# Where a staged kernel's semaphores are cleared and raised: Pool at the borders, or SyncE inside the stages

### What is the reference?

```python
def trunk_layer(x, cx, ...):          # run twice
    u = (rmsnorm(x, g_mix) * (1 + sc1) + sh1) @ w_in      # x, and cx likewise
    p, gq, gk, gv, gg, rf, rb, aq, ak, av = split_in(u)
    mix = concatenate([pool_mixer(p), gla_output(gla_bidir(...)), latent_attention(...)]) @ w_out
    x = x + ga1 * mix
    x = x + ga2 * squared_relu_mlp(rmsnorm(x, g_mlp) * (1 + sc2) + sh2, w_up, w_down)
# then: rmsnorm; a Mamba-2 scan and a gated delta rule side by side, each through a gated
# up-projection, summed; one more out-product and one more squared-relu MLP, each with a residual
```

### Which lines change?

`Stage.block()` no longer holds Pool's clears and raises, nor the second barrier. All names of semaphores stand in a table, `STAGES`. While a stage runs, SyncE, in a new method `renew`, clears the semaphores of the stage before and allocates and raises by one those of the stage after. Four stages that had no stream for SyncE get one with `renew` alone (attn, turn, split2, and res2 of the residual stages). The one semaphore that began at 9 now begins at 1, and the waits on it count 8 less.

```diff
     def block(self):
-        for s in self.core.spent:
-            self.nc.gpsimd.sem_clear(s)
-        for s, at in zip(self.sems, self.first):
-            self.nc.gpsimd.sem_inc(s, at)
-        self.nc.all_engine_barrier(sem_only=True)
-        for s in self.core.spent:
+        assert not self.mine, (self.name, list(self.mine))
+        return self.nc.Block(no_gpsimd_drain=True)
+
+    def renew(self, eng):
+        core = self.core
+        for s in core.spent:
+            eng.sem_clear(s)
             self.nc.release_semaphore(s)
-        self.core.spent = self.sems
-        return self.nc.Block(no_gpsimd_drain=True)
+        core.spent = self.sems
+        core.at += 1
+        core.take(eng)
...
 class Core:
+    def take(self, eng):
+        self.taken = {}
+        if self.at < len(STAGES):
+            name, what = STAGES[self.at]
+            for x in what.split():
+                self.taken[x] = self.nc.alloc_semaphore(f"{name}_{x}")
+                eng.sem_inc(self.taken[x], 1)
...
     # in setup, ahead of its Block
+    c.take(nc.sync)
...
     # proj: after SyncE's first loads; out, mlp2's kind, ssm, gdn, merge alike: ahead of the ring's loads
             def _(sp):
+                st.renew(sp)
                 ring.stream(sp, name)
...
     # attn, turn, split2
+            @block.sync
+            def _(sp):
+                st.renew(sp)
```

More of the change, by code:

```diff
@@ L32 @@
 C_POOL, C_GV, C_GG, C_AQ, C_AK, C_AV = 0, 256, 512, 768, 1280, 1408
+MODS = "mod_rows_ready mod_cols_full mod_cols_read"
+VEC_SUMS = "vec_loaded0 vec_loaded1 vec_summed vec_cols_full vec_cols_read"
+ROOTS = "sums root_ready rec_ready diag_ready spread"
+NORM = f"{ROOTS} scaled rounded split"
+PROJ = f"wr_loaded full read qk_read r_done qk_read_dve row_set wr_split vectors_made {VEC_SUMS} {NORM}"
+GLA = """loads cleared logits exps la_ready b_full b_ready diff ee level_ready a_full a_read own_full own_read step decays kd_ready
+         kdt_full kdt_read s_full s_ready o_full o_read o_sq o_root gated pool_loads wp_loads qk_loads wp_cleared means moved mixed
+         pooled qk_squared qk_summed qk_root"""
+ATTN = "k_ready turned rounded split v_ready scored maxed exped p_turned pT_first pT_rest o_full o_read inverted"
+TURN, OUT = "turned placed split", "read squared added cleared"
+MLP = f"{NORM} squared hid_rounded rel hid_ready cleared read out_sq added"
+SSM = """took z_full conv_done gated sil_ready am_ready dec_full dec_ready xs_turned xs_read b_turned btok_ready cb_full m_ready
+         p_full y_full s_ready yo_full y_sq root yn_ready yt_full placed step y_ready zeroed"""
+GDN = """took z_full conv_done gated sil_ready am_ready dec_full dec_ready qk_sq sums qk_root k_turned v_turned kk_full kq_full
+         ktok_ready vtok_ready um_ready w_full w_ready xy_full xy_ready ks_full r_ready vn_full vn_ready p_full s_ready o_full
+         o_ready o_sq root yn_ready yt_full placed step zeroed"""
+MERGE = "sig_ready rounded split up_read added"
+STAGES = (("setup", "loads act_done"), ("mod0", f"{MODS} x_loads turned placed squared added cleared vectors_made"),
+          ("proj0", PROJ), ("gla0", GLA), ("attn0", ATTN), ("turn0", TURN), ("out0", OUT), ("mlp0", f"{MLP} {VEC_SUMS}"),
+          ("proj1", PROJ), ("gla1", GLA), ("attn1", ATTN), ("turn1", TURN), ("out1", OUT), ("mlp1", f"{MLP} {VEC_SUMS}"),
+          ("norm2", f"{NORM} step replaced loads ws_split full turned taken summed soft ready cums chain vectors_made"),
+          ("ssm", SSM), ("merge_ssm", MERGE), ("gdn", GDN), ("merge_gdn", MERGE), ("split2", "rounded split"),
+          ("out2", "placed squared added cleared"), ("res2", f"{ROOTS} grown moved squared added cleared"), ("mlp2", MLP),
+          ("res_mlp2", f"{ROOTS} grown moved turned placed stored"))
 class Stage:
@@ L43, in __init__, with sem @@
         self.held = ExitStack()
-        self.sems, self.first = [], []
+        assert core.next_name() == name, (core.next_name(), name)
+        self.mine, self.sems = core.taken, list(core.taken.values())
     def __enter__(self):
         return self
[L49 to L53, removed]
+    def sem(self, what):
+        return self.mine.pop(what)
     def sb(self, what, shape, dt=F32):
@@ L287, with __init__, next_name @@
 class Core:
-    spent = []
+    def __init__(self, nc):
+        self.nc, self.spent, self.at = nc, [], 0
+    def next_name(self):
+        return STAGES[self.at][0]
+    def take(self, eng):
[5 more added lines that the diff above has]
+                eng.sem_inc(self.taken[x], 1)
 def setup(c, a, ctx):
@@ L1771, in _ @@
                                              c.ps[:, 4 + k % 4, :].rearrange("p (t f) -> p t f", t=LAT_TILES), ACT.Copy).then_inc(placed, 1)
-            if out is not None:
-                @block.sync
-                def _(sp):
+            @block.sync
+            def _(sp):
+                st.renew(sp)
+                if out is not None:
                     o = out.rearrange("a (t p) d -> p (a t) d", p=P)
@@ L1827, in mlp @@
         squared, hid_rounded, rel, hid_ready, cleared = (st.sem(s) for s in ("squared", "hid_rounded", "rel", "hid_ready", "cleared"))
-        read = st.sem("read", 9)
+        read = st.sem("read")
         out_sq, added = st.sem("out_sq"), st.sem("added")
@@ L1859, in one_pass @@
                         if before >= 8:
-                            pe.wait_ge(read, i * 8 + before - 8 + 10)
+                            pe.wait_ge(read, i * 8 + before - 8 + 2)
                         elif before >= 0:
@@ L1863, in one_pass @@
                         else:
-                            pe.wait_ge(read, i * 8 + before + 10)
+                            pe.wait_ge(read, i * 8 + before + 2)
                         if u < 8:
@@ L1911, in one_pass @@
                                 ring.round_ahead(act)
-                            act.wait_ge(read, i * 8 + j + 10)
+                            act.wait_ge(read, i * 8 + j + 2)
                             if j >= 2:
@@ L2875, in build @@
     with ExitStack() as ctx:
-        c = Core()
-        c.nc = nc
+        c = Core(nc)
         streams = [("mod0", a["s_mod0"], 16, 1), ("proj0", a["s_in0"], 16, 1), ("out0", a["s_out0"], 8, 1),
```

### Where does the old version spend its time?

How to read it: one execution, slowest core, us unless ns; L and a number is a source line. 1 busy time by engine, 2 the same in 40 slices (tenths; PEclk the granted TensorE clock), 3 DMA queues, 4 the chain that set the end, 5 groups by cost and what they waited for, 6 DMA issues and landing times. The chain is left out here.

```text
span 3951.4 us, 57506 instructions
## 1 busy us (share of the span) xinstructions
PE 3497.5 (89%) x22472; PEld 2971.5 (75%) x22472; DVE 2206.5 (56%) x3197; ACT 1271.7 (32%) x1862; POOL 1137.1 (29%) x556
## 2 busy tenths in 40 slices
PE   6978698999998976989996999799999996978998
PEld 3758687888887766878885888677778875757886
DVE  4658553655656465454454788624676665345334
ACT  4123342221222234432233445423343333223222
POOL 3205001322322230134432333233222221424442
PEclk8976798999999967999997999899999998988998
DMA  4430001323322600123321212122111111212231
GB/s 172 152 107 1 1 28 38 112 86 117 118 96 87 209 30 1 33 87 127 133 85 48 68 64 68 60 80 65 39 44 38 46 37 33 90 49 91 96 96 58
DMA packets 85329, 295.27 MB, mean 75 GB/s; under 512 B 13506, under 2 KB 14082, under 8 KB 84740
## 3 DMA queue, kind: packets, MB, share of 16 engines
q1 hardware_dynamic: 84836, 290.74, 22.1%
q10 hardware_dynamic: 288, 1.60, 0.1%
HBM read 290.21 MB, written 2.10 MB: 74 GB/s over the span
## 5 line engine op out<-in xcount | busy, mean ns | idle before, releaser
L245 POOL TENSOR_TENSOR mlp_slab_lo<-slab,mlp_slab_hi 128x1024 fp32r<-128x1024 f32 x144 | 361.2, 2511 | 484.6 <-ACT mlp_slab_hi L226 484.5
L245 POOL TENSOR_TENSOR slab_kept_lo<-slab,slab_kept_hi 128x1024 fp32r<-128x1024 f32 x99 | 243.8, 2463 | 749.5 <-ACT slab_kept_hi L226 749.5
L1949 DVE TENSOR_TENSOR mlp_hid_lo<-mlp_sq,mlp_hid_hi 128x512 fp32r<-128x512 f32 (+1 forms) x96 | 215.2, 2242 | 120.2 <-ACT mlp_hid_hi L1905 119.8
L119 PE MATMUL banks<-mlp_hid_hi,mlp_slab_hi 128*128 128x512 f32 (+1 forms) x768 | 279.6, 364 | 0.0
L120 PE MATMUL banks<-mlp_hid_lo,mlp_slab_hi 128*128 128x512 f32 (+1 forms) x768 | 278.8, 363 | 0.0
L121 PE MATMUL banks<-mlp_hid_hi,mlp_slab_lo 128*128 128x512 f32 (+1 forms) x768 | 278.6, 363 | 0.0
L226 ACT ACTIVATE mlp_slab_hi<-slab 128x1024 fp32r<-128x1024 f32 x144 | 151.5, 1056 | 376.5 <-PE banks L121 331.2
L120 PE MATMUL banks<-hT_mlp_lo,mlp_slab_hi 128*128 128x512 f32 (+1 forms) x576 | 205.2, 356 | 0.0
L119 PE MATMUL banks<-hT_mlp_hi,mlp_slab_hi 128*128 128x512 f32 (+1 forms) x576 | 205.0, 356 | 0.0
L121 PE MATMUL banks<-hT_mlp_hi,mlp_slab_lo 128*128 128x512 f32 (+1 forms) x576 | 204.7, 355 | 0.0
L1946 DVE TENSOR_TENSOR mlp_sq<-mlp_tmp 128x512 f32<-128x512 f32 (+1 forms) x96 | 99.0, 1031 | 178.8 <-ACT mlp_tmp L1900 178.8
(11 more groups left out here) (595 smaller groups left out, 9723.4 us busy)
## 6 DMA issues: line engine op xcount, KB each, us to landing
slab<-in_s_mlp_dram SPq DMA_DIRECT2D x192, 512.0 KB, 3.7
proj_vec_slab<-in_s_vec_proj_dram SPq DMA_DIRECT2D x64, 512.0 KB, 3.6
mlp_vec_slab<-in_s_vec_mlp_dram SPq DMA_DIRECT2D x64, 512.0 KB, 3.6
slab<-in_s_ssm_dram SPq DMA_DIRECT2D x48, 512.0 KB, 3.5
slab<-in_s_gdn_dram SPq DMA_DIRECT2D x48, 512.0 KB, 3.5
slab<-in_s_in_dram SPq DMA_DIRECT2D x32, 512.0 KB, 4.5
slab<-in_s_out_dram SPq DMA_DIRECT2D x24, 512.0 KB, 4.0
slab<-in_s_merge_ssm_dram SPq DMA_DIRECT2D x24, 512.0 KB, 3.5
```

Source lines behind the costliest of these rows:

```text
L119: nc.tensor.matmul(out, lhs.hi, rhs.hi, start=start, stop=False)
L245: self.nc.gpsimd.tensor_tensor(pair.lo[:], self.raw[u % slots][:], pair.hi[:].bitcast(F32), ALU.subtract).then_inc(self.split, 1)
L1949: nc.vector.tensor_tensor(hid.lo[:, u, :], sq[:, u % 2, :], hid.hi[:, u, :].bitcast(F32), ALU.subtract).then_inc(hid_ready, 1)
```

### What were the times without the change?

| what | value |
|---|---|
| device time, median of 3 | 3956.68 us (3951.86 to 3959.28) |
| span of the profiled execution, first to last instruction | 3951.4 us |
| PE busy | 3497.5 us, 89% |
| DVE busy | 2206.5 us, 56% |
| ACT busy | 1271.7 us, 32% |
| POOL busy | 1137.1 us, 29% |
| mean granted TensorE clock | 0.920 of full speed |

### What did the forecast say?

Between stages, Pool's clears and raises were taken to bound the kernel: 53 to 61 us on the path, less a few microseconds given back, net 54 us. 3956.7 - 54 = 3903 us, between 3890 and 3920 us.

### What happened to the run time?

The edit saved 1.6% of the run time.

The changed kernel takes 3896.16 us (median of 4, 3889.16 to 3898.42) against 3955.27 us (median of 4, 3951.86 to 3959.28) for the kernel before in the same measurement. The medians differ by 59 us. The ratio of their times is put at 0.9843 with a 95% interval of 0.9826 to 0.9859, that is 56 to 69 us less, so the changed kernel is faster. The spans of the two profiled executions, 3951.4 and 3894.4 us, differ by 57.0 us.

The account below looks back on a forecast made before the run.

Parts of the forecast that it names:

- The main cause: Between stages only Pool bounds the kernel, clearing and raising semaphores before a second barrier: 2.0 to 2.2 us for 24 or 25 instructions.
- The size: At the borders, 340 clears and 327 raises, 667 at 0.080 to 0.092 us each, give 53 to 61 us, all on the path.
- The give-back: A few microseconds lost: starting stages still wait for slabs, engines may find next instructions later; net gain 54 us.
- The work on SyncE: In merge_ssm, first slab loads wait for some 60 instructions, about 5 us; four slabs already buffered, so TensorE not run dry.
- strongest way to the other side: Late slab loads starve TensorE by 5 us in a dozen streaming stages: 60 us lost, about 3963 us; slower given 0.02.

### Why was the prediction right?

- **The main cause.** The forecast was that Pool's clears and raises, issued one after another while all engines stood at a second barrier, were nearly the whole time between stages, and that they would leave the path, with only the barrier at each Block's end (a stage's streams) staying. They did: the idle pauses at the 23 borders fell from 68.0 to 11.9 us, which is 56.0 of the 57.0 us between the two profiled spans. With a bare barrier put back at each border and the semaphore work left inside the stages the pauses came to 21.4 us and the time to 3905.4 us: 46.6 of the 56.0 us came with the clears and raises and 9.4 us with the barrier.
- **The size.** The forecast took 667 instructions at 0.080 to 0.092 us, the barrier's share included, for 53 to 61 us. 56.0 us is inside, and over the 665 instructions recorded at the 23 borders it is 0.084 us each. The count goes by records: the program raises 350 semaphores, of which 327 have a record. The borders from which the price was read lack one each as well, so the product stays (690 at 0.077 to 0.088 us is again 53 to 61 us). It worked because the price was read from the starts of neighbouring instructions and from the times at which a border was entered and left; the recorded lengths, 17 and 44 ns, would have given 340 x 0.044 + 327 x 0.017 = 20.5 us.
- **The give-back.** The forecast took a few microseconds off, since early stages would still wait for their slabs and engines might find their next instructions later, and so came to 54 us and 3903 us. No run shows this term, and none excludes it. mod0, the stage that streams its weights at the start, took 46.9 us before and 46.5 us after, so there nothing was given back. All 24 stages together took 3876.7 and 3876.0 us, but one of them, gla0, was just under 5 us shorter in the changed kernel's execution, where TensorE's granted clock was 0.67 over that stage and not 0.63 (last section); the other 23 took 4.2 us more. In the kernel with SyncE clearing and raising at the border, which has nothing added inside its stages, these 23 took 4.0 us more too, so 4 us are within what single executions differ by.
- **Luck in the number.** The measured 3896.2 us lies 7 us under the forecast: 1.4 us of it is the kernel before, 3955.3 us here and 3956.7 us in the forecast, and 5 us a gain of 59 us for 54 us. The two profiled spans differ by 57.0 us, of which the 5 us of gla0 are luck; without them it is 52 us. The forecast's 54 us stands between.
- **The work on SyncE.** The forecast was that loads leaving about 5 us late would not starve TensorE. In merge_ssm, a stage that streams weights, they leave 3.6 us late; with every clear issued five times they left 10 us late, and the stage took 143.3 us against 143.2. Before the change it took 141.8 us, but the 1.4 us are longer matmuls (135.3 and 136.7 us busy) and not waits. The forecast's strongest way to the other side, 5 us lost in each of a dozen stages, did not happen: with 1360 more clears the whole kernel took 3901.4 us, 5 us over the changed kernel and within the scatter.
- **Which part of the change did it.** Moving the work off the border, more than changing the engine: with SyncE clearing and raising at the border, as Pool had, the kernel took 3947.9 us beside 3954.2 us before; with Pool clearing and raising inside the stages it took 3901.3 us.

### What carries over to other kernels?

Where every engine is idle at once, look for semaphore instructions: this profile counts them as no busy time, and their price is the distance of their starts, not their recorded length (on Pool 0.071 us for a clear recorded as 0.044, and 0.078 us for a raise recorded as 0.017). Bookkeeping for the next stage can be done by an engine with room while the present stage runs; then a border costs its one barrier, here 0.3 to 0.6 us in place of 1.1 to 5.5 us. Before fearing the engine that takes the work over, see how far ahead its loads are needed: here a delay of 10 us in SyncE's loads left the stage's time as it was.

### What did the runs show of the hardware beyond that?

The same clears and raises follow each other faster on SyncE. At the border ahead of the last stage the 16 clears start within 1.0 us on Pool and within 0.8 us on SyncE; in the stage merge_ssm SyncE's 36 recorded raises start within 2.1 us, 0.060 us apart, though each record is 17 ns long. The Trainium skill, page "Perfetto Trace Analysis", section "Sequencer-only Instruction (DRAIN, etc)", says that a record holds only the execution, and that the push of the update and the next fetch lie outside it; the trace agrees, with 17 ns recorded and 60 ns between starts.

The stage gla0 came in two lengths, whatever the kernel: 177.1 us before, 177.2 with a bare barrier put back and with every clear issued five times, but 172.3 us in the changed kernel, 172.1 with SyncE clearing and raising at the border and 172.0 with Pool doing so inside the stages. Over the stage the mean granted clock is 0.63 in the three long ones and 0.67 in the three short ones, and TensorE, with the same 1060 matmuls, is busy for 131.8 to 132.0 and for 126.1 to 127.1 us. The difference lies in the middle of the stage. Windows of the kernel before, and then of the changed kernel at about the same work (busy time by engine, then the granted clock, the DMA share and GB/s):

```profile
300.00:340.00 40.00, 36.32 (x397) 33.71 (x397) 38.57 (x46) 15.20 (x13) 31.21 (x34) 0.76 0.01 2
340.00:354.00 14.00, 14.00 (x112) 12.32 (x112) 10.34 (x14) 4.21 (x5) 9.93 (x11) 0.50 0.00 0
354.00:384.00 30.00, 29.75 (x280) 29.56 (x278) 24.11 (x35) 6.04 (x5) 10.43 (x12) 0.50 0.00 1
```

```profile
289.00:329.00 40.00, 36.54 (x386) 33.91 (x385) 38.98 (x47) 15.16 (x13) 32.29 (x33) 0.73 0.01 2
329.00:343.00 14.00, 12.42 (x144) 10.81 (x144) 13.91 (x17) 5.45 (x6) 10.89 (x12) 0.74 0.01 2
343.00:369.00 26.00, 26.00 (x248) 26.00 (x246) 22.20 (x31) 4.64 (x4) 11.13 (x12) 0.50 0.00 1
```

After 40 us in which TensorE was busy about 36 us in both, it stands at 0.50, the level of 1.2 GHz, in the one, and at 0.74 on the mean in the other, and does 112 against 144 matmuls in 14 us. Then the changed kernel is at 0.50 as well, for 26 us, where the kernel before stays there for 30 us more. A difference of 5 us falls to kernels with the work at the border and to kernels with it inside, so single spans of this program are not to be compared more finely than that; why the clock falls at the one time or the other stays open.
